# Capping the weight loads that are under way at two and a half units, in a decoder layer on eight cores

## What was changed

The planner gets a second table, `LANDED`. It goes through `LOADS` and adds up sizes; when the sum of the loads up to and with unit u is above `UNDER_WAY` = 5 x 1024 columns (two and a half full units), it drops the oldest of them, and u's entry is the last one dropped. SP waits for the landing of that unit directly ahead of the load of u, behind the wait for the place. Nothing else differs.

```diff
 LOADS = ORDER[RING:]
+UNDER_WAY = 5 * SPLIT
+LANDED = {}
+_first, _sum = 0, 0
+for _i, _u in enumerate(LOADS):
+    _sum += SIZES[_u]
+    while _sum > UNDER_WAY:
+        _sum -= SIZES[LOADS[_first]]
+        LANDED[_u] = LOADS[_first]
+        _first += 1
...
+                if u in LANDED:
+
+                    sp.wait_ge(sem(f"raw{SLOT[LANDED[u]]}"), 16 * (USE[LANDED[u]] - (SLOT[LANDED[u]] == SLOT[0])))
                 load(u)
```

## What the kernel has to compute

```python
u = rms_norm(x, norm_mix)
q, k, v, qi, ki, wi, s_in, g_a, g_b = split(u @ w_in)
y_a = sparse_attention(q, k, v, qi, ki, wi, rel_bias)   # indexer, top-k keys, softmax
y_b = s5_branch(s_in, ...)                              # state-space layer, GLU
z = sigmoid(g_a) * (y_a @ w_branch_a) + sigmoid(g_b) * (y_b @ w_branch_b)
x = x + z @ w_out
x = x + cross_attention(rms_norm(x), rms_norm(mem), w_cross_q, w_cross_kv, w_cross_o)
x = x + (silu(a) * b) @ w_down    # a, b: causal width-3 convolution of rms_norm(x) @ w_up
```

## Where the time went without the edit

| | |
|---|---|
| median of 3 runs | 825.33 us |
| the profiled execution's own time | 826.58 us |
| span of the slowest core (3) in it | 824.6 us |
| other cores' spans | 812.3 to 821.2 us |
| TensorE busy, whole span | 746.7 us (91%) |
| DMA, whole span | 257.21 MB, mean 312 GB/s |
| matmuls busy in the last tenth of the span | 4 to 6 tenths of a slice |

### Its profile

How to read it: one execution, slowest core, us unless ns; L and a number is a source line. 1 busy time by engine, 2 the same in 40 slices (tenths; PEclk the granted TensorE clock), 3 DMA queues, 4 the chain that set the end, 5 groups by cost and what they waited for, 6 DMA issues and landing times.

```text
span 824.6 us, 19958 instructions; the slowest of 8 cores (812.3 to 824.6 us)
## 1 busy us (share of the span) xinstructions
PE 746.7 (91%) x9112; PEld 424.2 (51%) x9112; DVE 292.4 (35%) x491; ACT 141.9 (17%) x251; POOL 204.0 (25%) x300
## 2 busy tenths in 40 slices
PE   7999999999899999999979999999999986666664
PEld 6778888588678888844463333333333241111110
DVE  6973246797255776430323012121212032000001
ACT  7731212221032413220112010000000000000001
POOL 0788888953502000000000003030303032000000
PEclk9999999999788888889999999999999999999998
DMA  9959888879996898999998999999999999999995
GB/s 258 323 171 247 277 267 281 280 272 321 339 338 231 304 327 286 336 343 344 335 342 294 334 342 343 341 332 338 346 339 344 329 342 345 341 333 345 344 342 178
DMA packets 42260, 257.21 MB, mean 312 GB/s; under 512 B 4832, under 2 KB 4832, under 8 KB 14400
## 3 DMA queue, kind: packets, MB, share of 16 engines
q1 hardware_dynamic: 40176, 251.37, 90.0%
q10 hardware_dynamic: 2000, 4.57, 2.3%
HBM read 254.61 MB, written 1.18 MB: 310 GB/s over the span
## 4 chain that ended last, share of the span: by engine, by line
PE 43%; DMA 20%; DVE 1%; issue 1%; ACT 0%; DVEq 0%; ACTq 0%
PE bank L400 42%; DMA x_area<-wstream 4%; DMA late<-wstream 4%; DMA keys_area<-wstream 4%; DMA ring<-wstream 4%; DMA s_area<-wstream 4%; PE bank L451 0%; DVE s_area L980 0%; ACT L1593 0%; DVE ring_parts L1023 0%; DVE late L1583 0%; ACT queries L1840 0%; DVE s_rows L986 0%; DVE s_area L983 0%; DVEq L181 0%
## 5 line engine op out<-in xcount | busy, mean ns | idle before, releaser
L1910 POOL TENSOR_TENSOR relu<-queries,par 128x1024 f32<-128x1024 f32 (+1 forms) x6 | 16.3, 2714 | 385.2 <-DVE queries L990 385.2
L1910 POOL TENSOR_TENSOR s_area<-s_area 128x512 f32<-128x512 f32 (+9 forms) x102 | 90.6, 888 | 31.2 <-ACT s_area L1596 23.5
L400 PE MATMUL bank<-ring,acc 128*32 128x512 f32 (+1 forms) x912 | 96.3, 559 | 1.6 <-DMA ring<-wstream 1.5
L400 PEld LDWEIGHTS bank<-window,ring 128*64 128x64 f32 x2368 | 77.0, 146 | 17.4 <-issue 16.5
L400 PE MATMUL bank<-window,ring 128*64 128x66 f32 x2368 | 81.6, 232 | 3.5 <-issue 3.5
L400 PE MATMUL bank<-x_area_parts,ring_parts 128*128 128x256 f32 (+1 forms) x352 | 83.2, 350 | 1.5 <-DVE ring_parts L1023 1.5
L400 PE MATMUL bank<-ring_parts,x_area_parts 128*128 128x512 f32 x224 | 67.3, 407 | 3.7 <-DVE ring_parts L1016 2.1
L400 PE MATMUL bank<-s_area,acc 128*32 128x512 f32 (+1 forms) x624 | 68.3, 576 | 0.4 <-DMA s_area<-wstream 0.4
L400 PEld LDWEIGHTS bank<-x_area_parts,ring_parts 128*128 128x128 f32 x352 | 56.0, 201 | 18.0 <-issue 8.1
L400 PEld LDWEIGHTS bank<-ring,acc 128*32 128x32 f32 x912 | 29.1, 110 | 63.7 <-issue 55.6
L1023 DVE TENSOR_TENSOR ring_parts<-ring,ring_parts 128x1024 fp32r<-128x1024 f32 (+2 forms) x39 | 43.3, 1118 | 51.4 <-ACT ring_parts L1596 51.1
(11 more groups left out here) (276 smaller groups left out, 933.6 us busy)
## 6 DMA issues: line engine op xcount, KB each, us to landing
ring<-wstream SPq DMA_DIRECT2D x98, 1024.0 KB, 16.4
s_area<-wstream SPq DMA_DIRECT2D x55, 1024.0 KB, 21.7
x_area<-wstream SPq DMA_DIRECT2D x28, 1024.0 KB, 16.9
late<-wstream SPq DMA_DIRECT2D x25, 1024.0 KB, 18.4
ring<-wstream SPq DMA_DIRECT2D x23, 512.0 KB, 10.9
keys_area<-wstream SPq DMA_DIRECT2D x11, 1024.0 KB, 24.1
late<-xt SPq DMA_DIRECT2D x16, 256.0 KB, 15.9
ring<-wstream SPq DMA_DIRECT2D x8, 336.0 KB, 12.5
```

The lines of the kernel that those rows point to most:

```text
L400: return nc.tensor.matmul(out_, lhs, rhs, start=start, stop=stop)
L1910: return nc.gpsimd.tensor_tensor(out_, a, b, op)
```

## On the chip

Slower: a run takes 4.5% more time than it did.

| | before | changed |
|---|---|---|
| median of 4 runs each | 825.55 us | 863.2 us |
| lowest to highest | 825.3 to 825.8 | 860.7 to 864.6 |
| the profiled execution's own time | 826.58 us | 864.62 us |
| slowest core's span | 824.6 us (core 3) | 862.8 us (core 0) |

The changed kernel is slower: the ratio is 1.045, with an interval of 1.0423 to 1.0477. That is 37 to 38 us. The prediction was 867 us.

The account below looks back on a forecast made before the run. Weight loads were taken to bound the kernel's end. A loss of 35 us behind unit 139 plus 6 us ahead of it made 41 us, on 825.3 us: 867 us forecast, range 831 to 905.

Parts of the forecast that it names:

- What bounds the kernel: Late up and down stages: weight loads set the end, with a full DMA queue behind unit 139, 3.10 us a unit.
- The new period, L/2: Full loads: two land per issue-to-landing time L, so the period is L/2 or 3.10 us, whichever is longer; 3.4 taken.
- the three pairs: Cores 3 and 5 before: second load issued with the first under way; mean landing 7.33 us, bounding the period at 3.67.
- The term of the end: The 117 units behind unit 139 (73 up, 44 down): period 3.4 instead of 3.10 us, a loss of 35 us.
- The term ahead of it: Between the last m unit and unit 139: 25 full loads lose 7.5 us, less a 1.2 us hole, leaving 6 us.
- Mid stages free: Ahead of those 25 full loads: smaller units and early landings cover the cap, so it costs nothing.
- When TensorE begins to wait: Up stage: TensorE's early units run out and it begins to wait for up units at about 570 us.
- the store of 33 us: TensorE's lead in early units, 452 to 645 us: 33 less 6 leaves 27 us, used up in 33 units.
- SP's waits, issues, DMA share and rate: Signs in the late stages: landing waits take most of SP's time, issues near 0.33 us, DMA share 0.91, 310 GB/s.
- The cover holds: Rival for full loads: one unit under way keeps the DMA engines fed, no change, 825 to 828 us; chance 0.11.
- A shorter queue moves quicker: Rival for the 117 late loads: fewer queued requests give a 3.0 us period, 12 us less, 813 us; chance 0.05.
- Longer still: Rival for the late loads: period 3.95 us and 946 us, or TensorE's clock falls in pauses; chance 0.10 with periods above 3.7.

Follow-up runs that it names:

- tail_only: Changed kernel with the cap of two and a half units kept for up and down units alone; ratio 1.0451 to the kernel before.
- head_only: Changed kernel with the cap kept only for loads ahead of the first up unit, none behind it; ratio 0.9998 to the kernel before.
- cap3: Changed kernel with three full units allowed instead of two and a half, so two are under way at an issue; ratio 0.9988 to the kernel before.
- cap1: Changed kernel with one and a half units allowed, so one full unit alone is under way; 1230.5 us in one run.

## Review

### Why the prediction was right, and where it missed

*What bounds the kernel: right.* tail_only moves only the loads from up on, and the time follows whole.

*The new period, L/2: right.* L was put at 6.8 us and the period at 3.4; they are 6.7 and 3.38 (3.395 on the slowest core). The rows that bounded it did enclose it: the lone load (6.2 us, loss of zero) was too low, the three pairs (7.33) too high. The middle was chosen, not derived, and could have missed by some 30 us on either side: that the time came out within 4 us of the forecast is in part luck. The term of the end, 35 us, is 34.6.

*The term ahead of it: mis-sized.* 6 us were put down for 25 loads in front of unit 139. On the slowest cores it is 2.6 us, in the mean of the cores 5.3 (447.5 to 452.8). The sum of 41 us for a measured 38 is off by this term, less the 1.0 us of work behind the last landing, which had been put at nothing.

*Mid stages free: right.* head_only has the same waits in all of them and a ratio of 0.9998. Of the loads issued from 190 to 445 us ScalarE's split waited for 14.4 us in 3 waits instead of 10.9, and TensorE for none:

```profile
who waited for it (us, times):
  ACT ring_parts L1608: 14.4, 3
```

*When TensorE begins to wait: missed.* It was forecast for about 570 us. The first up unit behind 139 that TensorE has to wait for lands between 522 and 548 us, on core 0 last of all; the chain of core 0 goes over from matmuls to loads even before:

```profile
443.24 85.29 PE bank L409 x791
528.53 6.21 DMA ring<-wstream
```

The step that failed is the store of 33 us, reduced by 6. By the time from its landing to its use, unit 139 was 27 to 36 us early on the eight cores before (mean 31.0), and is 15 to 22.5 us early now (mean 19.8). So 11 us are gone and not 6: the unit lands 5.3 us later in the mean, and TensorE also comes to it 5.9 us sooner. Why it comes sooner stays open. The low clock of core 3 from 200 to 240 us (0.79) doesn't explain its large store, since core 0 was granted 1.00 there and had 33.0 us as well. Core 0 of the changed kernel, with 22.5 us in hand, uses them up at 0.82 us a unit in 27 units, not 33. The date costs nothing in the sum: once loads set the end, it does not matter when TensorE notices.

*SP's waits, issues, DMA share and rate: right,* by the rows above (0.33 us; 0.90 to 0.92 for 0.91; 311 to 313 GB/s for 310). The work behind the last landing grew from 9.8 to 10.8 us.

*The rivals.* "The cover holds" falls: one unit of cover is 3.1 us, and the DMA engines still idle 8 to 10% of the time. It is true one step later, with two units of cover (cap3). "A shorter queue moves quicker" falls: at three, four or sixteen units the period stays at 3.09 to 3.10, and an 8 KB packet of the last 117 loads takes 382 or 383 ns in the mean of the cores, as before; at two it is 378, and at one 372, which is 3% at most and never reaches the time. "Longer still" falls: the granted clock is 0.98 from 700 to 812 us, where TensorE pauses for 45 of 112 us, and the worst landing behind 454 us is 8.2 us.

*The two parts of a load.* By cap1 a lone load takes 0.96 + 0.35 us around its packets and 0.6 between the engines, 1.9 us in all, and 3.0 us of packets. By these numbers a second load under way should cover the 1.9, and the period should stay at 3.09; the changed kernel and cap3 show that it takes a third. The Trainium skill, "DMA: Bandwidth & Descriptors", section "Anatomy of one DMA — SWDGE (gpsimd) path", has for a DMA that GpSimd issues a fixed 2.0 us and bytes / 436 GB/s, an estimate of 2.4 us for 1 MiB. These loads are issued by SyncE on all eight cores at once. The fixed part is near their 1.9 us; the second part is not, since 1 MiB takes 3.0 us of packets here, and the measurement decides. The prediction set the rule aside on the time of the whole load, and so did not see that one of its parts fits.

**What stays open.** Of a period of 3.38 us the 16 engines are busy 8 x 0.378 = 3.02 us each, so each idles 0.36 us a unit in the mean. The packet records show when. In the changed kernel, from 560 to 780 us, fewer than 16 packets are under way for 40 to 44% of the time (9 to 15% before). The fewest, 12 to 13, are under way some 1.75 to 2.25 us behind an issue. Each unit has 6 to 7 pauses of over 0.15 us on an engine, if each packet is put on the engine that fell idle last before it. In the median such a pause ends 2.05 to 2.26 us behind the last issue, on all eight cores. That is later than a lone load of cap1 needs to have 16 packets under way, 1.73 us behind its issue.

So an engine gets packets of the new load only some 0.35 + 0.06 + 2.1 = 2.5 us after the last part of the load two in front of it has moved, and has 3.0 us of packets of the load between. It runs dry if it was over 0.5 us ahead of the last engine. The 16 parts of a load land within 1.4 to 1.6 us of each other (the cores' medians of the last 117 loads; one load in ten needs over 2.2 us). These numbers fit, but that the spread is the cause is argued and not shown: it was never changed by itself. Nor is it known why a new load's packets reach the engines later with another load under way. Whether always the same engine is last, or each in turn, the packet records don't tell, since they don't name the engine. A wait on only some of the 16 parts of a landing would test it and wasn't tried.

### What to carry to other kernels

Where transfers set the end, count what is under way, and don't read a time to landing of 33 us as an ill: divide it by the units queued. Here three loads of 1 MiB must be under way; at two 4.5% are lost, at one 49%. The time to landing of a lone load over the period, 4.94 / 3.09 = 1.6, would have asked for two. So take one more than it asks for, and measure: whether that is enough for other sizes no run here shows. If a cap is needed for another reason, set it a step above, where it is free here, and don't cut the loads finer for its sake: the halves cost 1.8% by themselves; and test the cost on the side that sets the end, for elsewhere even a DMA share of 0.86 cost nothing.

### What was not expected of the hardware

- Loads of half a unit, with rows of 4 KB instead of 8 KB, cost 1.7% of the megabytes that a full queue moves (37.49 for 38.13 in 112 us), and 1.8% of this kernel.
- The DMA engines' packets are hardly any quicker with less queued: 383 ns with sixteen units allowed, 372 with one.
- Without a cap the 16 parts of one load land further and further apart, on core 3 from 1.3 to 3.2 us, on core 6 up to 7.7 us late in the kernel. At ten units queued this costs nothing that can be measured. A cap at four units, of which a small gain was thought possible for this reason, leaves 2.9 to 5.7 us (the cores' medians); at three units it is 1.8 to 2.6 us, at two 1.4 to 1.6, and no cap gains anything.
- With one unit under way TensorE is busy for 71% of the span (86% in the changed kernel), with more and longer pauses, and its clock is the lowest of all kernels here, 0.856 to 0.867 in the mean of each core. The page's row of the granted clock, in tenths over 40 slices, core 6:

```profile
PEclk9998989888897799798898888888888886778776
```

It is one run, so what brought it about isn't settled.
